# Latent attention on 96-row score products and 128-column value products, in steps of one head

## Chip, cores and metric

One core of one Trainium2 chip runs the whole program: a model of several mixer layers in fp32. The metric is the device time of one launch in microseconds. The change touches one stage of it, latent attention, and the last part of the stage that prepares its operands.

## What is computed

Sixteen heads attend from 1024 query tokens to 1280 key tokens (256 of context, 1024 of the sequence). A head's score is the sum of two products: 64 dimensions of its own (`nope`), and 32 rotated dimensions (`rope`), whose keys all heads share.

```python
def attend(qn, qr, kn, kr, v):
    s = (jnp.einsum("bqhd,bkhd->bhqk", qn, kn)
         + jnp.einsum("bqhd,bkd->bhqk", qr, kr)).astype(F32) * scale
    p = jax.nn.softmax(s, axis=-1).astype(v.dtype)
    return jnp.einsum("bhqk,bkhd->bqhd", p, v)
```

All of it is fp32. `scale` is 96 ** -0.5.

## The kernel before

`program` (L4360) runs stages one after the other, with a barrier of all engines between them. `latent_projections` (L1669) writes queries, keys, rotated parts and values to DRAM, and near its end loads the operands of the first pair of heads into buffers that are free by then (`pair0`, L4407): in its SyncE queue these are the functions at L1760 to L1782, and L1814 to L1819. The stage ends when all 17 loads (`PAIR0_LOADS`) and all stores have landed.

`latent_attention` (L2080) then works in 32 groups. A group is a pair of heads (two heads, stacked on 128 partitions) and two tiles of 128 queries, so it has four score tiles of 128 x 1280. Each engine has its own hand-written order of the group's parts, and semaphores tie them.

- TensorE, `scores` (L2233): for each of three chunks of keys (512, 512, 256), four products of 64 rows (L2245), in the upper or lower half of the array by head, then four products of 32 rows (L2251), each in a quarter of its own, added to the first. Each of the four score tiles has one PSUM bank. A chunk's products wait until VectorE has read the chunk before from the same bank.
- VectorE, `read_scores` (L2180): copies a bank to SBUF, scaled, with the running maximum; `maxima` (L2188) makes the negative maximum.
- ScalarE, `exp` (L2147): the exponential over 1280 columns in place, with its sum; one for each score tile.
- TensorE, `fill` (L2254): ten times four transposes of 128 x 128 (L2261) into a ring of three PSUM banks; ScalarE, `move` (L2152): copies each bank to SBUF (`pT`).
- TensorE, `values` (L2264): for each head ten key tiles by two query tiles, the head's 64 columns of `v` stationary and 128 columns of `pT` moving (L2272); the two query tiles go to the lower and upper 64 partitions of the output. 
- VectorE, `evacuate` (L2196), TensorE, `turn_back` (L2276, one transpose, L2278), VectorE, `normalise` (L2202).

TensorE's order in a group (L2280 to L2308): scores of the next group's chunk 0, turn back, two fills, values of the last group's second head, three fills, turn back, chunk 1, two fills, values of this group's first head, chunk 2, three fills. SyncE loads the operands of pair p when pair p - 2 is done (L2139): seven DMAs a pair.

In the trace an fp32 product has two records, a transpose has one.

Of the kernel before, what the change touches and what calls it, by code (L numbers as in the profile page):

```python
# [13 lines left out]
P = 128  # L14
# [4 lines left out]
BANK = 512  # L19
# [1646 lines left out]
PAIR0_LOADS = 17  # L1666


def latent_projections(nc, core, a, q_dram, qr_dram, k_dram, kr_dram, v_dram, hT, hT_dram, w_cq, w_cq_in, pair0, pair0_in):  # L1669
# [34 lines left out]
    with ExitStack() as mem:  # L1704
# [21 lines left out]
        with nc.Block() as block:  # L1726

            @block.sync
            def _(sp):
# [28 lines left out]
                pair_rows = lambda t: t[0:2].rearrange("h d t -> (h d) t")  # L1758

                def queries_and_keys_of_first_pair():  # L1760
                    sp.wait_ge(c_made, STEPS)
                    for k in range(BUFFERS):
                        sp.wait_ge(nope_stored[k], 16 * sum(n % BUFFERS == k for (_, g, p), n in nope_at.items() if g == 0 or (g == 1 and p == 0)))
                    sp.dma_start(pair0["q"], pair_rows(q_dram)).then_inc(pair0_in, 16)
                    sp.dma_start(pair0["k"][:, X], pair_rows(k_dram)[:, X]).then_inc(pair0_in, 16)

                def query_ropes_of_first_pair(h):
                    for k in range(2):
                        sp.wait_ge(qr_stored[k], X_TILES // 2 * 16)
                    for i in range(2):  # L1770
                        sp.dma_start(pair0["qr"][(2 * h + i) * B_ROPE:(2 * h + i + 1) * B_ROPE, :], qr_dram[h]).then_inc(pair0_in, 16)
# [44 lines left out]
                for p in range(0, PAIRS, 2):  # L1816
                    store_nope("k", 2, p, 4)
                    if p == 0:
                        sp.dma_start(pair0["k"][:, 0:CTX_TILES * P], nope[:, nope_at[("k", 2, 0)] % BUFFERS, 0:CTX_TILES * P]).then_inc(pair0_in, 16)  # L1819
# [260 lines left out]
def latent_attention(nc, core, q_dram, qr_dram, k_dram, kr_dram, v_dram, o, pair0, prefetch):  # L2080
# [5 lines left out]
    GROUPS_OF_PAIR, PAIRS = QT // 2, H // 2  # L2086
    G, FILLS, BLOCKS = PAIRS * (QT // 2), 4 * KT // 4, 4
    CHUNKS = [slice(c, min(c + BANK, K)) for c in range(0, K, BANK)]
    NC, LOADS = len(CHUNKS), 7
    TURNS = 3  # L2090
    unit = lambda h, i: 2 * h + i
    with ExitStack() as mem:
        sb = lambda n, shape: mem.enter_context(nc.sbuf_tensor(f"{name}_{n}", shape, F32))
        qT, kT, v = sb("qT", [P, 2, QT * P]), sb("kT", [P, 2, K]), sb("v", [P, 2, KT, 2 * B_V])
        qr, kr = sb("qr", [P, 2, QT * P]), sb("kr", [P, K])
        s_sb, pT, oT = sb("s", [P, 2, 4, K]), sb("pT", [P, 2, 2 * K]), sb("oT", [P, 2, P])
        smax, top, negm = sb("smax", [P, 2, 4, NC]), sb("top", [P, 2, 4]), sb("negm", [P, 2, 4])
        total, inverse = sb("total", [P, 2, 4]), sb("inverse", [P, 2, 4])
        pair_in = [nc.alloc_semaphore(f"{name}_pair_in{s}") for s in range(2)]
        pT_moved = [nc.alloc_semaphore(f"{name}_pT_moved{n}") for n in range(TURNS)]  # L2100
        s_read = [nc.alloc_semaphore(f"{name}_s_read{i}") for i in range(2)]
        kr_in, s_made, top_made, neg_made, p_made, pT_made, o_made, oT_moved, back_made, inverse_made, back_read = (
            nc.alloc_semaphore(f"{name}_{n}") for n in (
                "kr_in", "s_made", "top_made", "neg_made", "p_made", "pT_made", "o_made", "oT_moved", "back_made", "inverse_made", "back_read"))
        s_banks, pT_banks, o_banks = [core.banks(n) for n in range(4)], [core.banks(4 + n) for n in range(TURNS)], [core.banks(7)[:, n * 2 * P:(n + 1) * 2 * P] for n in range(2)]
        slot = lambda g: (g // GROUPS_OF_PAIR) % 2
        tile = lambda g: 2 * (g % GROUPS_OF_PAIR)

        def operands(g):
            s = slot(g)  # L2110
            if g < GROUPS_OF_PAIR:
                return tuple(pair0[n] for n in ("q", "k", "qr", "kr", "v"))
            return qT[:, s, :], kT[:, s, :], qr[:, s, :], kr[:, :], v[:, s, :, :]

        with nc.Block() as block:

            @block.sync
            def _(sp):
                values_of = v_dram.rearrange("(t p) n -> p t n", p=P)

                def load(p):
                    slot = p % 2
                    done = pair_in[slot]
                    both = lambda t: t[2 * p:2 * p + 2].rearrange("h d t -> (h d) t")
                    sp.dma_start(qT[:, slot, :], both(q_dram)).then_inc(done, 16)
                    sp.dma_start(kT[:, slot, :], both(k_dram)).then_inc(done, 16)
                    for h in range(2):
                        for i in range(2):
                            rows = slice(unit(h, i) * B_ROPE, (unit(h, i) + 1) * B_ROPE)
                            sp.dma_start(qr[rows, slot, :], qr_dram[2 * p + h]).then_inc(done, 16)  # L2130
                    sp.dma_start(v[:, slot, :, :], values_of[:, :, 2 * p * B_V:(2 * p + 2) * B_V]).then_inc(done, 16)

                load(1)
                for n in range(4):
                    sp.dma_start(kr[n * B_ROPE:(n + 1) * B_ROPE, :], kr_dram).then_inc(kr_in, 16)
                load(2)
                sp.wait_ge(o_made, 2 * GROUPS_OF_PAIR)
                prefetch(sp)
                for p in range(3, PAIRS):  # L2139
                    sp.wait_ge(o_made, 2 * GROUPS_OF_PAIR * (p - 1))  # L2140
# [3 lines left out]
            def _(act):  # L2144
                one_table(act)

                def exp(g, j):  # L2147
                    act.wait_ge(neg_made, 2 * g + j // 2 + 1)
                    act.activation(s_sb[:, g % 2, j, :], s_sb[:, g % 2, j, :], ACT.Exp, bias=negm[:, g % 2, j:j + 1],  # L2149
                                   accum_out=total[:, g % 2, j:j + 1]).then_inc(p_made, 1)  # L2150

                def move(g, f):  # L2152
                    h, at = f // (FILLS // 2), f % (FILLS // 2)
                    act.wait_ge(pT_made, FILLS * g + f + 1)
                    if g and at == 0:
                        act.wait_ge(o_made, 2 * (g - 1) + h + 1)
                    turn = (FILLS * g + f) % TURNS
                    act.activation(pT[:, h, at * BANK:(at + 1) * BANK], pT_banks[turn], ACT.Copy).then_inc(pT_moved[turn], 1)  # L2158
# [3 lines left out]
                for g in range(G):  # L2162
                    move(g, 0)
                    move(g, 1)
                    exp(g, 2)
                    for n in range(2, 5):
                        move(g, n)
                    exp(g, 3)
                    for n in range(5, 8):
                        move(g, n)  # L2170
                    if g + 1 < G:
                        exp(g + 1, 0)
                    move(g, 8)
                    move(g, 9)
                    if g + 1 < G:
                        exp(g + 1, 1)

            @block.vector
            def _(dve):
                def read_scores(g, c, j):  # L2180
                    if c == 0 and g >= 2:
                        dve.wait_ge(pT_made, FILLS * (g - 1))
                    dve.wait_ge(s_made, NC * g + c + 1)
                    cols = CHUNKS[c]
                    dve.tensor_scalar(s_sb[:, g % 2, j, cols], s_banks[j][:, 0:cols.stop - cols.start], SCALE, NEG, ALU.mult, ALU.max,  # L2185
                                      accum_out=smax[:, g % 2, j, c:c + 1]).then_inc(s_read[j % 2], 1)

                def maxima(g, h):  # L2188
                    rows = slice(2 * h, 2 * h + 2)
                    for i in range(2):  # L2190
                        dve.wait_ge(s_read[i], 2 * (NC * g + NC - 1) + h + 1)
                    dve.tensor_reduce(top[:, g % 2, rows], smax[:, g % 2, rows, :], mybir.AxisListType.X, ALU.max).then_inc(top_made, 1)
                    dve.wait_ge(top_made, 2 * g + h + 1)
                    dve.tensor_scalar(negm[:, g % 2, rows], top[:, g % 2, rows], -1.0, None, ALU.mult).then_inc(neg_made, 1)  # L2194

                def evacuate(g, h):  # L2196
                    dve.wait_ge(o_made, 2 * g + h + 1)
                    if g:
                        dve.wait_ge(back_made, 2 * (g - 1) + h + 1)
                    dve.tensor_copy(oT[:, h, :], o_banks[h][:, 0:P]).then_inc(oT_moved, 1)  # L2200

                def normalise(g, h):  # L2202
                    rows = slice(2 * h, 2 * h + 2)
                    head = 2 * (g // GROUPS_OF_PAIR) + h
                    dve.wait_ge(p_made, 4 * g + 2 * h + 2)
                    dve.reciprocal(inverse[:, g % 2, rows], total[:, g % 2, rows]).then_inc(inverse_made, 1)
                    dve.wait_ge(inverse_made, 2 * g + h + 1)
                    dve.wait_ge(back_made, 2 * g + h + 1)
                    dve.tensor_tensor(o[:, tile(g):tile(g) + 2, head * B_V:(head + 1) * B_V], o_banks[h][:, P:2 * P].rearrange("q (i d) -> q i d", i=2),
                                      fan(inverse[:, g % 2, rows], B_V), ALU.mult).then_inc(back_read, 1)  # L2210

                for g in range(-1, G + 1):
                    if g >= 1:
                        evacuate(g - 1, 0)
                        normalise(g - 1, 0)
# [2292 lines left out]
```

## Time and profile before

| | us |
|---|---|
| median of 3 runs (4074.6 to 4082.69) | 4081.69 |
| span of the profiled execution | 4072.7 |
| TensorE (PE) busy | 3849.9, 95% |
| TensorE weight loads (PEld) busy | 2300.5, 56% |
| VectorE (DVE) busy | 1705.5, 42% |
| ScalarE (ACT) busy | 1216.5, 30% |

The profiled execution is one run; its span reaches from its first to its last instruction. An engine's busy time is an average over all stages, each of which has its own limit. The records of matmuls are pipelined and their ends are modelled, so spacing is read from start to start. L-numbers are lines of the kernel before; names before and after the arrow are what an instruction writes and reads.

### The profile page before, as it was taken

To read this page: it belongs to the slowest core of one execution; us is meant where nothing else is said; L and a number is where in the kernel's file an instruction comes from. 1 tells how busy PE (TensorE), PEld (TensorE's weight loads), DVE (VectorE), ACT (ScalarE), POOL (GpSimd) and SP (SyncE) were. 2 spreads that over 40 slices of the span, in tenths; PEclk is the share of its full clock that TensorE was granted. 3 is DMA by queue.
4 is the path that set the end of the run, shared out by engine and by line. 5 is a ranking of instruction groups with operands and counts; after the bars stand their busy time and mean duration, and the time that the engine had idled before them with its cause. 6 is when DMAs were issued, how large, how long until landed. Compare 5 with 4: busy or idle time off the path is not lost. (4 is left out here: it accounts for less than half of the span.)

```text
span 4072.7 us, 70205 instructions
## 1 busy us (share of the span) xinstructions
PE 3849.9 (95%) x29666; PEld 2300.5 (56%) x29666; DVE 1705.5 (42%) x3625; ACT 1216.5 (30%) x2209; POOL 803.2 (20%) x491
## 2 busy tenths in 40 slices
PE   8999999989999999999998998997999988988998
PEld 3458854445456666644554446443544468888643
DVE  3346643232144444432332008225644466565422
ACT  1147731112256556411221009112200132222124
POOL 0000023400000000142000000333112126675442
PEclk9999999999999999999999999998999999999999
DMA  6000033242321010212002000111232221212301
GB/s 227 21 21 2 2 104 114 83 103 84 118 81 39 24 48 25 74 42 73 32 16 104 16 16 28 62 42 27 83 132 85 80 86 61 70 45 88 114 6 41
DMA packets 174413, 256.15 MB, mean 63 GB/s; under 512 B 50596, under 2 KB 96148, under 8 KB 174102
## 3 DMA queue, kind: packets, MB, share of 16 engines
q1 hardware_dynamic: 174104, 251.67, 17.9%
q8 instruction: 238, 3.90, 0.4%
q14 instruction: 71, 0.58, 0.0%
HBM read 189.33 MB, written 62.05 MB: 62 GB/s over the span
## 5 line engine op out<-in xcount | busy, mean ns | idle before, releaser
L2185 DVE TENSOR_SCALAR_CACHE_REDUCE la_s<-psum 128x512 f32<-128x512 f32 (+1 forms) x384 | 210.3, 598 | 192.0 <-PE psum L2251 191.8
L2158 ACT ACTIVATE la_pT<-psum 128x512 f32<-128x512 f32 x320 | 173.0, 594 | 216.8 <-PE psum L2261 216.8
L963 POOL TENSOR_TENSOR lg_seven_s<-other_columns 128x512 f32<-128x512 f32 x4 | 5.1, 1265 | 891.4 <-POOLq L112 870.9
L2149 ACT ACTIVATE la_s<-la_s,la_negm 128x1280 f32<-128x1280 f32 x128 | 174.6, 1364 | 18.6 <-DVE la_negm L2194 14.8
L270 PE MATMUL psum<-room,columns 128*128 128x512 f32 x400 | 173.4, 592 | 0.4 <-DMA room<-in_even_w_in_dram 0.4
L2261 PE MATMUL psum<-ident,la_s 128*128 128x128 f32 x1280 | 166.2, 277 | 0.1
L2261 PEld LDWEIGHTS psum<-ident,la_s 128*128 128x128 f32 x1280 | 138.9, 140 | 40.7 <-issue 35.2
L4266 PE MATMUL psum<-rs_inverse,rs_Z 64*64 64x64 f32 x2560 | 156.3, 223 | 5.7 <-DVE rs_Z L4118 2.8
L4264 PE MATMUL psum<-rs_Z,rs_inverse 64*64 64x64 f32 x2048 | 135.6, 224 | 17.3 <-DVE rs_Z L4118 16.5
L2245 PE MATMUL psum<-la_kT,la_qT 64*128 64x512 f32 (+1 forms) x672 | 143.0, 544 | 7.4 <-DVE la_s L2185 7.4
L4266 PEld LDWEIGHTS psum<-rs_inverse,rs_Z 64*64 64x64 f32 x2560 | 136.7, 139 | 7.5 <-issue 7.3
L963 POOL TENSOR_TENSOR pg_seven_s<-pg_other_pair 128x512 f32<-128x512 f32 x4 | 6.5, 1623 | 675.6 <-ACT pg_other_pair L2863 675.6
L2272 PE MATMUL psum<-la_pT,la_v 128*64 128x128 f32 x2240 | 134.6, 275 | 0.7 <-ACT la_pT L2158 0.7
L831 DVE CUSTOM_DVE_ANT_0 wa_s<-psum,window_mask_rows 128x640 f32<-128x640 f32 (+1 forms) x128 | 100.7, 787 | 71.5 <-PE psum L886 71.5
L270 PEld LDWEIGHTS psum<-room,columns 128*128 128x128 f32 x400 | 75.9, 190 | 96.4 <-issue 96.1
L4264 PEld LDWEIGHTS psum<-rs_Z,rs_inverse 64*64 64x64 f32 x2048 | 117.9, 140 | 20.2 <-issue 18.6
L2272 PEld LDWEIGHTS psum<-la_pT,la_v 128*64 128x64 f32 x2240 | 121.2, 137 | 10.1 <-issue 9.0
L963 POOL TENSOR_TENSOR wg_seven_s<-other_columns 128x512 f32<-128x512 f32 x5 | 6.3, 1269 | 591.6 <-POOLq L112 543.8
L4126 DVE TENSOR_TENSOR rs_inverse<-rs_inverse,psum 128x512 f32<-128x512 f32 (+1 forms) x160 | 101.1, 632 | 45.2 <-PE psum L4266 44.5
L789 ACT ACTIVATE wa_s<-wa_s,wa_negm 128x640 f32<-128x640 f32 (+2 forms) x160 | 117.3, 742 | 0.4 <-DVE wa_negm L834 0.3
L4251 PE MATMUL psum<-rs_inverse,rs_A 64*64 64x64 f32 x2560 | 107.2, 222 | 10.5 <-DVE rs_inverse L4112 8.8
L984 PE MATMUL psum<-rp_t,rp_seven_s 128*128 128x512 f32 x256 | 115.7, 595 | 0.0
(674 smaller groups left out, 8198.8 us busy)
## 6 DMA issues: line engine op xcount, KB each, us to landing
later_slot<-in_ada_w_dram SPq DMA_DIRECT2D x16, 1024.0 KB
rwkv_raw<-x_rows SPq DMA_DIRECT2D x64, 256.0 KB, 2.0
room<-rwkv_raw SPq DMA_DIRECT2D x32, 512.0 KB, 4.7
room<-in_even_w_in_dram SPq DMA_DIRECT2D x6, 2048.0 KB, 9.4
room<-in_odd_w_in_dram SPq DMA_DIRECT2D x6, 2048.0 KB, 12.7
ada_slots<-in_ada_w_dram SPq DMA_DIRECT2D x8, 1024.0 KB, 9.4
rwkv_raw<-room SPq DMA_DIRECT2D x16, 512.0 KB, 2.6
latent_v<-lp_v SPq DMA_DIRECT2D x10, 512.0 KB, 2.8
```

Source lines behind the costliest of these rows:

```text
L270: last = pe.matmul(out[:, c:c + w], left[:, k, :], right[:, k, c:c + w], start=(k == 0), stop=(k == kd - 1))
L789: act.activation(s_sb[:, u % 2, b, 0:n], s_sb[:, u % 2, b, 0:n], ACT.Exp, scale=SCALE, bias=negm[:, par, k:k + 1], accum_out=total[:, par, ...
L984: last = pe.matmul(bank, left[:, k, :], right[:, k, :], start=fresh and k == 0, stop=k == HK - 1, skip_group_check=True)
L2149: act.activation(s_sb[:, g % 2, j, :], s_sb[:, g % 2, j, :], ACT.Exp, bias=negm[:, g % 2, j:j + 1], accum_out=total[:, g % 2, j:j + 1]).th ...
L2158: act.activation(pT[:, h, at * BANK:(at + 1) * BANK], pT_banks[turn], ACT.Copy).then_inc(pT_moved[turn], 1)
L2185: dve.tensor_scalar(s_sb[:, g % 2, j, cols], s_banks[j][:, 0:cols.stop - cols.start], SCALE, NEG, ALU.mult, ALU.max, accum_out=smax[:, g % ...
L2245: pe.matmul(s_banks[unit(h, i)][:, 0:width], q_of[rows, queries(i)], k_of[rows, cols], start=True, stop=False)
L2261: last = pe.transpose(pT_banks[turn][:, n * P:(n + 1) * P], s_sb[:, g % 2, j, t * P:(t + 1) * P], core.ident)
L2272: last = pe.matmul(o_banks[h][i * B_V:(i + 1) * B_V, 0:P], v_of[:, t, h * B_V:(h + 1) * B_V], pT[:, h, i * K + t * P:i * K + (t + 1) * P], ...
L4251: last = pe.matmul(core.banks(2 + m % 2)[chunk(c), n * C:(n + 1) * C], A[chunk(c), 0, h, 0, :], T[chunk(c), h, :], start=True, stop=True)
L4264: pe.matmul(bank[chunk(c), n * C:(n + 1) * C], TT[chunk(c), h, :], Z[chunk(c), h, :], start=True, stop=True)
L4266: last = pe.matmul(bank[chunk(c), (GH + n) * C:(GH + n + 1) * C], Z[chunk(c), h, :], TT[chunk(c), h, :], start=True, stop=True)
```

## The change

- Operands are kept by head: `qT` and `kT` get a slot for each head of a pair, with the 64 own dimensions in partitions 0 to 63 and the 32 rotated ones in 64 to 95. The scores of a head and a query tile are then one product of 96 rows for each chunk of keys. The rotated keys are loaded once for each slot and head.
- The unit of the order is a step: one head and two query tiles, 64 of them. A step has two score tiles. Score chunks alternate between two pairs of PSUM banks, and they run two steps ahead (one group ahead before). The probabilities get three buffers of two tiles (two of four before).
- Values: `v` of both heads (128 columns) is stationary, and the two query tiles (256 columns, two runs of 128) are moving. Ten products a step, in two halves of five. The output has 128 partitions, of which the 64 of the step's head are copied out by `evacuate`.
- `turn_back` runs once for two steps: two transposes into a bank of the ring of three, which `normalise` (two multiplies) then frees.
- Loads: 7 a pair as before; for the first pair 14 instead of 17, split by head.

```diff
-PAIR0_LOADS = 17
+PAIR0_LOADS = 14
@@ latent_projections, SyncE @@
-                    sp.dma_start(pair0["q"], pair_rows(q_dram)).then_inc(pair0_in, 16)
-                    sp.dma_start(pair0["k"][:, X], pair_rows(k_dram)[:, X]).then_inc(pair0_in, 16)
+                    for h in range(2):
+                        sp.dma_start(pair0["q"][h][0:B_NOPE, :], q_dram[h]).then_inc(pair0_in, 16)
+                        sp.dma_start(pair0["k"][h][0:B_NOPE, X], k_dram[h][:, X]).then_inc(pair0_in, 16)
...
-                    for n in range(4):
-                        sp.dma_start(pair0["kr"][n * B_ROPE:(n + 1) * B_ROPE, cols], kr_dram[:, cols]).then_inc(pair0_in, 16)
+                    for h in range(2):
+                        sp.dma_start(pair0["k"][h][B_NOPE:B_QK, cols], kr_dram[:, cols]).then_inc(pair0_in, 16)
...
@@ latent_attention, ScalarE @@
+                for s in range(S):
+                    if s + 1 < S:
+                        exp(s + 1, 0)
+                    move(s, 0)
+                    move(s, 1)
+                    if s + 1 < S:
+                        exp(s + 1, 1)
+                    for f in range(2, FILLS):
+                        move(s, f)
@@ VectorE @@
+                    if ahead:
+                        read_scores(s + 2, 0)
+                    if back_at(s) is not None:
+                        normalise(back_at(s))
+                    if ahead:
+                        read_scores(s + 2, 1)
+                    if 1 <= s <= S:
+                        evacuate(s - 1)
+                    if ahead:
+                        read_scores(s + 2, 2)
+                        maxima(s + 2)
@@ TensorE @@
-                    for i in range(2):
-                        if chunk:
-                            pe.wait_ge(s_read[i], 2 * chunk)
-                        for h in range(2):
-                            rows = slice(h * B_NOPE, (h + 1) * B_NOPE)
-                            pe.matmul(s_banks[unit(h, i)][:, 0:width], q_of[rows, queries(i)], k_of[rows, cols], start=True, stop=False)
...
-                    for h in range(2):
-                        for i in range(2):
-                            rows = slice(unit(h, i) * B_ROPE, (unit(h, i) + 1) * B_ROPE)
-                            last = pe.matmul(s_banks[unit(h, i)][:, 0:width], qr_of[rows, queries(i)], kr_of[rows, cols], start=False, stop=True)
-                    last.then_inc(s_made, 1)
+                    for i in range(2):
+                        if chunk >= 2:
+                            pe.wait_ge(s_read, 2 * (chunk - 2) + i + 1)
+                        pe.matmul(score_bank(s, c, i)[:, 0:width], q_of[0:B_QK, (t + i) * P:(t + i + 1) * P], k_of[0:B_QK, cols], start=True, stop=True).then_inc(s_made, 1)
...
-                    for t in range(KT):
-                        for i in range(2):
-                            last = pe.matmul(o_banks[h][i * B_V:(i + 1) * B_V, 0:P], v_of[:, t, h * B_V:(h + 1) * B_V],
-                                             pT[:, h, i * K + t * P:i * K + (t + 1) * P], start=(t == 0), stop=(t == KT - 1))
+                    for t in tiles:
+                        last = pe.matmul(o_bank, v_of[:, t, :], pT[:, s % 2, :, t * P:(t + 1) * P], start=(t == 0), stop=(t == KT - 1), skip_group_check=True)
...
+                for s in range(S + 2):
+                    ahead, here, behind = s + 2 < S, s < S, 1 <= s <= S
+                    if back_at(s) is not None:
+                        turn_back(back_at(s))
+                    if ahead:
+                        scores(s + 2, 0)
+                    if here:
+                        fill(s, 0)
+                    if behind:
+                        values(s - 1, range(0, KT // 2))
+                    if here:
+                        fill(s, 1)
+                    if ahead:
+                        scores(s + 2, 1)
+                    if here:
+                        fill(s, 2)
+                    if behind:
+                        values(s - 1, range(KT // 2, KT))
+                    if here:
+                        fill(s, 3)
+                    if ahead:
+                        scores(s + 2, 2)
+                    if here:
+                        fill(s, 4)
```

## Rows read from the trace of the kernel before

**Rows 1.** The page: its span, and TensorE's share of it (busy us, instructions).

```profile
span 4072.7 us, 70205 instructions
PE 3849.9 (95%) x29666; PEld 2300.5 (56%) x29666; DVE 1705.5 (42%) x3625; ACT 1216.5 (30%) x2209; POOL 803.2 (20%) x491
```

**Rows 2.** Windows, mid-stage: length; PE, PEld, DVE, ACT, POOL busy; clock; DMA share, GB/s.

```profile
1400.00:1500.00 100.00, 98.38 (x951) 66.54 (x950) 47.00 (x195) 61.60 (x103) 0.00 (x0) 1.00 0.09 26
```

**Rows 3.** Waits, 1190 to 1686: who waited for whom, us, times, longest.

```profile
PE psum L2245 <- DVE la_s L2185: 7.0, 27, 0.3
```

**Rows 4.** Timeline, TensorE, one group and the next's first row: start, us, instruction.

```profile
1652.79 1.99 PE L2245 MATMUL psum<-la_kT,la_qT 64*128 64x512 f32 x8 [0.24 <-DVE la_s L2185]
1654.71 1.14 PE L2251 MATMUL psum<-la_kr,la_qr 32*128 32x512 f32 x8
1655.78 0.33 PE L2278 MATMUL psum<-ident,la_oT 128*128 128x128 f32 x1
...
1656.91 2.40 PE L2272 MATMUL psum<-la_pT,la_v 128*64 128x128 f32 x40
1659.25 1.53 PE L2261 MATMUL psum<-ident,la_s 128*128 128x128 f32 x12
1660.62 0.27 PE L2278 MATMUL psum<-ident,la_oT 128*128 128x128 f32 x1
...
1667.16 1.13 PE L2245 MATMUL psum<-la_kT,la_qT 64*128 64x256 f32 x8
...
1668.87 1.53 PE L2261 MATMUL psum<-ident,la_s 128*128 128x128 f32 x12
1670.64 1.99 PE L2245 MATMUL psum<-la_kT,la_qT 64*128 64x512 f32 x8 [0.24 <-DVE la_s L2185]
```

**Rows 5.** Timeline, TensorE: the chunk of 256 keys, 26 groups earlier.

```profile
1202.55 1.13 PE L2245 MATMUL psum<-la_kT,la_qT 64*128 64x256 f32 x8
```

**Rows 6.** Timeline, TensorE, another stage: full-array products and transposes back to back.

```profile
2836.37 0.60 PE L3609 MATMUL psum<-ident,room 128*128 128x128 f32 x4
2836.81 3.60 PE L984 MATMUL psum<-room,rp_seven_s 128*128 128x512 f32 x8
2840.25 1.88 PE L3641 MATMUL psum<-first_weights,rp_hidden 65*128 65x512 f32 x4
2841.97 0.60 PE L3609 MATMUL psum<-ident,room 128*128 128x128 f32 x4
```

**Rows 7.** Context keys (L2039): timeline, then the line's weight loads and products (ns min/median/max).

```profile
1105.50 7.07 PE L2039 MATMUL psum<-lp_cT,lp_w_k 128*128 128x256 f32 x32
...
L2039 PEld LDWEIGHTS psum<-lp_cT,lp_w_k x96: 190/190/190, 940.1 to 1112.0; 128*128 128x128 f32 x96
L2039 PE MATMUL psum<-lp_cT,lp_w_k x96: 379/592/593, 940.5 to 1112.2; 128*128 128x512 f32 x64, 128*128 128x256 f32 x32
```

**Rows 8.** Timeline, TensorE, retention: full-array products of 128 moving columns.

```profile
1948.79 1.06 PE L2505 MATMUL psum<-ret_v,ret_k_dec 128*128 128x128 f32 x8
1949.74 0.49 PE L2511 MATMUL psum<-ret_state,ret_q_decT 128*128 128x128 f32 x2
```

**Rows 9.** The page's groups: ScalarE's moves and exponentials (busy, mean ns, idle before).

```profile
L2158 ACT ACTIVATE la_pT<-psum 128x512 f32<-128x512 f32 x320 | 173.0, 594 | 216.8 <-PE psum L2261 216.8
...
L2149 ACT ACTIVATE la_s<-la_s,la_negm 128x1280 f32<-128x1280 f32 x128 | 174.6, 1364 | 18.6 <-DVE la_negm L2194 14.8
```

**Rows 10.** Timeline, TensorE: the stage's first products.

```profile
1119.09 3.78 PE L2245 MATMUL psum<-first_weights,columns 64*128 64x512 f32 x8 [6.51 <-PEq L112]
```

**Rows 11.** Windows: the first 6 us of the stage.

```profile
1119.00:1125.00 6.00, 5.80 (x16) 1.78 (x16) 0.04 (x1) 1.28 (x1) 0.00 (x0) 0.50 0.81 272
```

**Rows 12.** Timeline: the stage's last values and its last normalisation.

```profile
1700.63 2.40 PE L2272 MATMUL psum<-la_pT,la_v 128*64 128x128 f32 x40 [0.73 <-ACT la_pT L2158]
...
1703.86 0.29 DVE L2209 TENSOR_TENSOR latent_o<-psum,la_inverse 128x128 f32<-128x128 f32 x1 [0.42 <-PE psum L2278]
```

**Rows 13.** Timeline, SyncE's queue near the end of the stage before.

```profile
1109.95 1.70 SPq L1782 DMA_DIRECT2D first_weights<-latent_krT  x4
```

More of the change, by code:

```diff
@@ L2092, in latent_attention @@
+    back_at = lambda s: (s - 3) // 2 if s >= 3 and s % 2 else None
+    order = [entry for s in range(S + 2) for entry in ([("back", back_at(s))] if back_at(s) is not None else []) + ([("fill", s, f) for f in range(FILLS)] if s < S else [])]
+    ring_at = {entry: n for n, entry in enumerate(order)}
+    turn_of = lambda *entry: (ring_at[entry] % TURNS, ring_at[entry] // TURNS)
     with ExitStack() as mem:
         sb = lambda n, shape: mem.enter_context(nc.sbuf_tensor(f"{name}_{n}", shape, F32))
-        qT, kT, v = sb("qT", [P, 2, QT * P]), sb("kT", [P, 2, K]), sb("v", [P, 2, KT, 2 * B_V])
@@ L2103, in latent_attention @@
             nc.alloc_semaphore(f"{name}_{n}") for n in (
[L2104 to L2113, printed above, removed]
+                "kr_in", "s_made", "s_read", "top_made", "neg_made", "p_made", "pT_made", "o_made", "oT_moved", "back_made", "inverse_made"))
@@ L2145, in _, with exp @@
                 one_table(act)
[L2147 to L2158, printed above, removed]
+                def exp(s, i):
+                    act.wait_ge(neg_made, s + 1)
+                    if s >= 6:
+                        act.wait_ge(inverse_made, s // 2 - 2)
+                    act.activation(s_sb[:, s % SLOTS, i, :], s_sb[:, s % SLOTS, i, :], ACT.Exp, bias=negm[:, s % 2, i:i + 1],
+                                   accum_out=total[:, s // 2 % 3, i, head_of(s):head_of(s) + 1]).then_inc(p_made, 1)
@@ L2160, in _, with move @@
+                def move(s, f):
+                    act.wait_ge(pT_made, FILLS * s + f + 1)
+                    if s >= 2 and f == 0:
+                        act.wait_ge(o_made, s - 1)
+                    turn, _ = turn_of("fill", s, f)
+                    act.activation(pT[:, s % 2, :, :].rearrange("p i k -> p (i k)")[:, f * BANK:(f + 1) * BANK], pT_banks[turn], ACT.Copy).then_inc(pT_moved[turn], 1)
                 exp(0, 0)
                 exp(0, 1)
[L2162 to L2176, printed above, removed]
+                for s in range(S):
[7 more added lines that the diff above has]
+                        move(s, f)
@@ L2196, in evacuate @@
[L2196 to L2215, printed above, removed]
[L2216 to L2229 removed]
+                        dve.wait_ge(s_made, 2 * (NC * s + c) + i + 1)
@@ new lines, in _ @@
+                for s in range(2):
+                    for c in range(NC):
+                        read_scores(s, c)
+                    maxima(s)
+                for s in range(S + 2):
+                    ahead = s + 2 < S
+                    if ahead:
[9 more added lines that the diff above has]
+                        maxima(s + 2)
@@ L2276, in turn_back, with values @@
-                def turn_back(g, h):
-                    pe.wait_ge(oT_moved, 2 * g + h + 1)
-                    pe.transpose(o_banks[h][:, P:2 * P], oT[:, h, :], core.ident).then_inc(back_made, 1)
-                for g in range(-1, G + 1):
-                    ahead, here, behind = g + 1 < G, 0 <= g < G, g >= 1
+                def values(s, tiles):
+                    if tiles.start == 0:
+                        for f in range(FILLS - TURNS, FILLS):
+                            turn, turned = turn_of("fill", s, f)
+                            pe.wait_ge(pT_moved[turn], turned + 1)
+                        if s:
+                            pe.wait_ge(oT_moved, s)
+                    v_of = operands(s)[2]
+                    for t in tiles:
+                        last = pe.matmul(o_bank, v_of[:, t, :], pT[:, s % 2, :, t * P:(t + 1) * P], start=(t == 0), stop=(t == KT - 1), skip_group_check=True)
+                    if tiles.stop == KT:
+                        last.then_inc(o_made, 1)
@@ new lines, in turn_back @@
+                def turn_back(g):
+                    pe.wait_ge(oT_moved, 2 * g + 2)
+                    turn, turned = turn_of("back", g)
+                    if turned:
+                        pe.wait_ge(pT_moved[turn], turned)
+                    for i in range(2):
+                        last = pe.transpose(pT_banks[turn][:, i * P:(i + 1) * P], oT[:, g % 2, i * P:(i + 1) * P], core.ident)
+                    last.then_inc(back_made, 1)
+                for s in range(2):
+                    for c in range(NC):
+                        scores(s, c)
```

166 lines of the change are left out of this document (75 added, 91 removed).

## The prediction

> **What bounds the kernel now.** I read the page's engine lines first, to see which engine can bound at all: TensorE is busy for 95% of a 4072.7 us span [rows 1]. The change touches one stage, so everything is read there. A window in its middle shows TensorE busy 98.38 of 100 us at full granted clock, VectorE 47.00 and ScalarE 61.60 [rows 2]. The view of waits for that stretch shows what TensorE itself waits for: VectorE's reading of the scores, 7.0 us in 496 us [rows 3]. So the stage is TensorE's stream of work back to back, and the question is only how long the new stream is.
>
> The timeline of one group (two heads, two query tiles) gives the old stream, read by starts, because ends of matmuls overlap the next start [rows 4]. The period is 1670.64 - 1652.79 = 17.85 us; over 26 groups it is (1667.16 - 1202.55) / 26 = 17.87 [rows 4, 5]. Each fp32 product has two records. A score chunk of 512 keys takes 1.92 us for eight 64-row records and 1.07 for eight 32-row records, 2.99 together, and there are two of them; the chunk of 256 takes 1.71; a head's values take 2.34 for 40 records, twice; a turn back with eight transposes 1.13, twelve transposes 1.37 [rows 4]. A gap of 0.40 stands before the next group: its row names the wait for VectorE, and 1668.87 + 1.37 = 1670.24 is where the transposes would have ended.
>
> **What a full-array product costs.** The new products use 96 rows by 128 columns, and 128 rows by 128 columns. The timeline of another stage has such work back to back: eight 128-row records of 512 columns take 3.44 us (0.430 each), four 65-row records 1.72 (0.430 too), four transposes 0.44 (0.110) [rows 6]. Two things are read there. A product of 65 rows costs what one of 128 rows does, so 96 rows, which lie between, cost 0.430 as well. And changing between products and transposes in groups of four costs nothing visible. For 256 moving columns the row is the context keys' product: 32 records in 7.07 us, the last one lasting 0.379, so (7.07 - 0.38) / 31 = 0.216 each, with the 190 ns weight loads hidden [rows 7].
>
> Against this stand the tiled records of today: 64 rows by 512 columns at 1.92 / 8 = 0.240, 32 rows at 0.134, values of 128 moving columns at 0.0585 [rows 4]. They are well below the full-array prices (0.430 for 512 columns, about half of 0.216 for 128), because two or four of them lie in the array at once. The change gives this up.
>
> **The change part by part.**
>
> Scores. Removed per group: 2 x 2.99 + 1.71 = 7.69 us. Added per step of one head: two chunks of 512 by two tiles by two records, 8 x 0.430 = 3.44, and 4 x 0.216 = 0.86 for the chunk of 256; 4.30 a step, 8.60 a group. Fewer instructions (12 products a group where there were 24), yet 0.91 us more.
>
> Values. Removed: 2 x 2.34 = 4.68. Added per step: ten products of 256 moving columns, 20 records x 0.216 = 4.32; 8.64 a group. That is 3.96 more. The stationary operand now has both heads' 128 columns and only 64 rows of the result are read, so half of the work is thrown away, where before two column tiles ran side by side. The moving operand is now two runs of 128, 5120 bytes apart; no row shows such a read for a product. Bounds: none cheaper than 0.216, since the same number of columns goes through; at worst two separate products of 128, 2 x 0.95 / 8 = 0.238 [rows 8]. I take 0.216, the row with the same count, and keep 1280 x 0.022 = 28 us for the range.
>
> Transposes. Their number stays: 40 for the probabilities and 2 for the turn back. In full-array company they take 0.110 each: 4.62 a group. Today they take 17.85 - 7.69 - 4.68 - 0.40 = 5.08, as they pay for the changes of tiling around them.
>
> The wait. TensorE's 0.40 a group goes: scores had one bank for each head and tile, so a new chunk waited for the reading of the last one; now chunks alternate between two pairs of banks and the chunk before last is what must be read. What is late next: nothing that I find. VectorE and ScalarE do the same reads, exponentials and moves (8.4 and 11.0 us a group from 47.00 and 61.60 per 100 us), and the group grows longer. The tightest place is the values of a step, which wait for its last move of 0.594; behind the last transposes TensorE has first 1.72 us of the next scores and 0.44 of transposes. Next is exp of 1.364 on ScalarE, which stands ahead of the moves of a step; the third transposed bank of that step is wanted only after 2.2 us of values and 1.7 of scores [rows 9]. The normalisation now reads a bank of the ring, which is wanted again three entries later, again behind values. Each of these covers is over 1 us.
>
> Sum per group: 8.60 + 8.64 + 4.62 = 21.86 against 17.85: +4.01, and 32 groups give +128.3.
>
> The Trainium skill speaks for this change in one place: "TensorEngine Tiling (Array Packing)", Key Properties, says that changing the tiling mode drains the engine, and the new stage has no such changes. The rows say what that can be worth. With perfect sharing today's records would take 16 x 0.215 + 16 x 0.1075 + 8 x 0.108 + 8 x 0.054 for scores (6.46), 80 x 0.054 for values (4.32) and 4.62 for transposes: 15.40. The group takes 17.45 without its wait, so all changes together cost at most 2.05 us, or 66 us in the stage, and this is already inside the sum. The lost sharing is 21.86 - 15.40 = 6.46 us a group. So the drain is there, and is a third of what is given up.
>
> Start and end of the stage. It runs from 1119.09 to 1703.86 + 0.29 = 1704.15, 585.1 us [rows 10, 12]. 32 x 17.85 = 571.2 leaves 13.9 for start and end. The first 5.8 us of products run at a granted clock of 0.50, the lower of its two levels (1.2 GHz), after the 6.51 us idle before the stage [rows 10, 11]; that costs 2.9 and stays. The rest of the 13.9 is mostly the first group, where TensorE waited for reading with nothing else to do. The new start lays six chunks ahead of the loop in two pairs of banks, 8.6 us of products against less than a whole group's 8.4 us of VectorE work, and the first exponential ends before the first transposes: I count no wait. The end has a wait for the last move, 0.73 today, kept at 0.7, and 1.1 from the last product to the last normalisation, to which the second transpose and the second multiply add 0.3 [rows 12]. New stage: 32 x 21.86 + 2.9 + 0.7 + 1.4 = 704.5, against 585.1: **+119.4 us**.
>
> DMAs. The first pair's loads become 14 where there were 17: four loads instead of two for queries and keys, two for four in the query ropes, four for eight in the key ropes, two for one in the context keys. The part that stands ahead of the stage's last stores is the key ropes, four issues in 1.70 us, of which two go, and one issue is added behind them [rows 13]. The stage's end could come 0.4 us earlier or, if the 64-partition loads land later, about as much later; counted at nothing, 1 us each way. Each later pair still takes seven loads, all issued over 60 us before their use.
>
> **Rivals.**
> - Waits come back. If every step, not every group, leaves TensorE 0.40 us short (a move stuck behind an exponential, or the ring of three with the turn back in it), 64 x 0.40 = 26 us come on top: 4227. For it: ScalarE's order has exp ahead of the moves, and values need all five moves. Against it: the covers above.
> - The two-run moving operand costs as two products: +28, so 4229. Nothing in the trace speaks for it but the missing row.
> - The other side: products of values are bound by their number and not by their columns. Then a 256-column record costs what a 128-column record costs today, 0.0585, the group takes 21.86 - 40 x (0.216 - 0.0585) = 15.56, and the time is 4201 - 1280 x 0.1575 = 3999, faster than before. It decides from a record of 0.123 us down (0.216 - 119.4 / 1280). Against it stands the row of 256 moving columns at 0.216 [rows 7], for it only that the trace has no such product with this stationary operand.
>
> **How the numbers follow.** The profiled execution has a span of 4072.7 us; the median of the runs is 4081.7, 9.0 above it, which is what lies around the span. The forecast is 4081.7 + 119.4 = 4201. Its chance is 0.78, with 4190 to 4212 as its own range (cold start, start and end, DMAs, 0.003 us in a record's price). Waits 0.10, two runs 0.07, number-bound 0.04, and 0.01 for something that cancels the loss. The range reaches over the two slower rivals: 4190 to 4230. About 0.2% (8 us) is what a measurement can tell from no change; slower 0.95, same 0.01, faster 0.04.
>
> **What would show it.** In the profile after: score records of 512 columns 0.430 us apart and value records 0.216 apart; four transposes in 0.44; a period of 10.9 us a step; TensorE waiting for no engine between the first transposes and the last step; VectorE's and ScalarE's busy time in the stage as before, a fifth thinner per us. I am wrong if the value records stand closer than 0.123 us, or if rows of TensorE name ScalarE or VectorE as what ended an idle time in every step. Other stages should keep their lengths within a microsecond.

## The result, and the profile after

The changed kernel takes 4199.2 us (median; 4195.1 to 4201.1) where the kernel before takes 4081.0 in the same runs: the ratio is 1.0294, 95% interval 1.0282 to 1.0306. The change makes the kernel slower by about 118 us. The profiled execution has a span of 4193.3 us, 120.6 more than before.

The page after, its span and its engines' busy time (to be held against [rows 1]):

```profile
span 4193.3 us, 66127 instructions
PE 3985.1 (95%) x27618; PEld 2443.2 (58%) x27618; DVE 1739.1 (41%) x3593; ACT 1233.7 (29%) x2209; POOL 802.5 (19%) x491
```

TensorE has 2048 records fewer and is busy 135.2 us longer. VectorE and ScalarE have 34 and 17 us more; they bound nothing here, and the last part says where most of it stands.

The mid-stage window, which answers to [rows 2]: length, then busy time of PE, PEld, DVE, ACT and POOL, granted clock, DMA share and GB/s.

```profile
1400.00:1500.00 100.00, 100.00 (x486) 74.39 (x485) 42.02 (x147) 51.80 (x83) 0.00 (x0) 1.00 0.13 32
```

TensorE has no idle time left and half as many records (486 for 951). So the new stage does better at keeping TensorE fed, and still takes longer.

The timeline of TensorE over two steps (one group's work), which answers to [rows 4]:

```profile
1505.05 0.38 PE L2278 MATMUL psum<-ident,la_oT 128*128 128x128 f32 x2
1505.27 1.88 PE L2247 MATMUL psum<-la_kT,la_qT 96*128 96x512 f32 x4
1506.99 0.60 PE L2256 MATMUL psum<-ident,la_s 128*128 128x128 f32 x4
1507.43 2.32 PE L2268 MATMUL psum<-la_pT,la_v 128*128 128x256 f32 x10
1509.59 0.60 PE L2256 MATMUL psum<-ident,la_s 128*128 128x128 f32 x4
1510.02 1.88 PE L2247 MATMUL psum<-la_kT,la_qT 96*128 96x512 f32 x4
1511.74 0.60 PE L2256 MATMUL psum<-ident,la_s 128*128 128x128 f32 x4
1512.18 2.33 PE L2268 MATMUL psum<-la_pT,la_v 128*128 128x256 f32 x10
1514.34 0.60 PE L2256 MATMUL psum<-ident,la_s 128*128 128x128 f32 x4
1514.78 1.03 PE L2247 MATMUL psum<-la_kT,la_qT 96*128 96x256 f32 x4
1515.64 0.60 PE L2256 MATMUL psum<-ident,la_s 128*128 128x128 f32 x4
1516.08 1.88 PE L2247 MATMUL psum<-la_kT,la_qT 96*128 96x512 f32 x4
...
1526.90 0.38 PE L2278 MATMUL psum<-ident,la_oT 128*128 128x128 f32 x2
1527.12 1.88 PE L2247 MATMUL psum<-la_kT,la_qT 96*128 96x512 f32 x4
```

Read by starts: 1527.12 - 1505.27 = 21.85 us for two steps, where a group took 17.85. Four score records of 512 columns take 1.72 (0.430 each), ten value records of 256 columns 2.16 (0.216 each), four transposes 0.43 to 0.44. Each of these is the price read beforehand in other stages [rows 6, 7].

### The profile page after: what moved, and what is told of

It is laid out like the page before. It is cut to its first block and busy times, and to the rows that moved or that the text cites. A ratio compares the mean times of both kernels' runs of the same rounds, so it can differ in the third digit from the quotient of the medians.

```text
span 4193.3 us, 66127 instructions
## 1 busy us (share of the span) xinstructions
PE 3985.1 (95%) x27618; PEld 2443.2 (58%) x27618; DVE 1739.1 (41%) x3593; ACT 1233.7 (29%) x2209; POOL 802.5 (19%) x491
## 5 line engine op out<-in xcount | busy, mean ns | idle before, releaser
L2186 DVE TENSOR_SCALAR_CACHE_REDUCE la_s<-psum 128x512 f32<-128x512 f32 (+1 forms) x384 | 231.1, 603 | 280.0 <-PE psum L2247 275.5
L2164 ACT ACTIVATE la_pT<-psum 128x512 f32<-128x512 f32 x320 | 190.5, 597 | 327.5 <-PE psum L2256 327.4
L2247 PE MATMUL psum<-la_kT,la_qT 96*128 96x512 f32 (+1 forms) x672 | 268.5, 522 | 0.0
L2268 PE MATMUL psum<-la_pT,la_v 128*128 128x256 f32 x1120 | 260.4, 380 | 1.5 <-ACT la_pT L2164 1.4
L2268 PEld LDWEIGHTS psum<-la_pT,la_v 128*128 128x128 f32 x1120 | 204.3, 190 | 25.0 <-issue 1.8
L2256 PEld LDWEIGHTS psum<-ident,la_s 128*128 128x128 f32 x1280 | 159.8, 141 | 84.7 <-issue 65.7
L2256 PE MATMUL psum<-ident,la_s 128*128 128x128 f32 x1280 | 191.4, 273 | 0.1
L2247 PEld LDWEIGHTS psum<-la_kT,la_qT 96*128 96x128 f32 x672 | 114.2, 190 | 56.8 <-issue 47.1
## 6 DMA issues: line engine op xcount, KB each, us to landing
room<-in_odd_w_in_dram SPq DMA_DIRECT2D x6, 2048.0 KB, 12.8
```

The costliest lines, as they stand in the source:

```text
L2164: act.activation(pT[:, s % 2, :, :].rearrange("p i k -> p (i k)")[:, f * BANK:(f + 1) * BANK], pT_banks[turn], ACT.Copy).then_inc(pT_moved ...
L2186: dve.tensor_scalar(s_sb[:, s % SLOTS, i, cols], score_bank(s, c, i)[:, 0:cols.stop - cols.start], SCALE, NEG, ALU.mult, ALU.max, accum_ou ...
L2247: pe.matmul(score_bank(s, c, i)[:, 0:width], q_of[0:B_QK, (t + i) * P:(t + i + 1) * P], k_of[0:B_QK, cols], start=True, stop=True).then_in ...
L2256: last = pe.transpose(pT_banks[turn][:, n * P:(n + 1) * P], s_sb[:, s % SLOTS, i, t * P:(t + 1) * P], core.ident)
L2268: last = pe.matmul(o_bank, v_of[:, t, :], pT[:, s % 2, :, t * P:(t + 1) * P], start=(t == 0), stop=(t == KT - 1), skip_group_check=True)
```

## Experiments

The theory: today's tiled products are cheap because two or four of them lie in the array at once, and a record's price is its moving columns, divided by how many share the array. The change gives the sharing up. The rivals of this theory: records are paid by number; the waste of half the stationary columns is what costs; the loss is in the scores or the new order; changes of tiling are what tiled products really cost. "Before" in ratios is the kernel before on the same chip.

### Only the values back on two column tiles

```diff
-                        last = pe.matmul(o_bank, v_of[:, t, :], pT[:, s % 2, :, t * P:(t + 1) * P], start=(t == 0), stop=(t == KT - 1), skip_group_check=True)
+                        for i in range(2):
+                            last = pe.matmul(o_bank[i * B_V:(i + 1) * B_V, 0:P], v_of[:, t, head_of(s) * B_V:(head_of(s) + 1) * B_V],
+                                             pT[:, s % 2, i, t * P:(t + 1) * P], start=(t == 0), stop=(t == KT - 1), skip_group_check=True)
```

`evacuate` then copies all 128 partitions, and `normalise` takes one head at a time.

> The changed kernel with the values put back on two column tiles (64 stationary columns, two products of 128 moving side by side); scores stay at 96 rows. Sharing theory (what the change costs is that two tiles no longer lie in the array at once): a step's values fall from 4.32 to about 2.34 us plus some 0.3 us for each of the four blocks a group that now change the tiling, so the group takes about 18.6 instead of 21.85 us and the time is 4085 to 4100. Rival (the loss sits in the scores or in the new order, not in the values): less than half of the 119 us comes back, over 4140.

Measured: 4100.6 us, ratio 1.0054 (1.0038 to 1.0069) where the full change had 1.0294. That is 0.6 us above the range expected. So four fifths of the loss come back with the values. TensorE's timeline, with the first rows of three steps:

```profile
1501.42 1.88 PE L2247 MATMUL psum<-la_kT,la_qT 96*128 96x512 f32 x4
...
1510.91 1.88 PE L2247 MATMUL psum<-la_kT,la_qT 96*128 96x512 f32 x4
1512.63 0.60 PE L2256 MATMUL psum<-ident,la_s 128*128 128x128 f32 x4
1513.17 1.31 PE L2269 MATMUL psum<-la_pT,la_v 128*64 128x128 f32 x20
1514.41 0.66 PE L2256 MATMUL psum<-ident,la_s 128*128 128x128 f32 x4
1514.90 1.88 PE L2247 MATMUL psum<-la_kT,la_qT 96*128 96x512 f32 x4
...
1520.20 1.88 PE L2247 MATMUL psum<-la_kT,la_qT 96*128 96x512 f32 x4
```

Half a step's values take 1.24 us (20 records) where they took 2.16 (10 records). The transposes ahead take 0.54 and those behind 0.49, where both took 0.44: 0.15 us. Another 0.15 stands inside the block: its pairs follow each other every 0.109 us, which makes 1.09 for ten pairs, and only the first and the last pair take longer. Two steps take 1520.20 - 1501.42 = 18.78 us (18.6 expected), 0.93 more than a group before. That remainder is 0.91 for the scores, 0.28 for the values (four blocks at 1.24 where there were two at 2.34) and 0.14 for the transposes beside them, less the gap of 0.40.

### Half the stationary columns, no second tile

```diff
-                        last = pe.matmul(o_bank, v_of[:, t, :], pT[:, s % 2, :, t * P:(t + 1) * P], start=(t == 0), stop=(t == KT - 1), skip_group_check=True)
+                        rows = slice(head_of(s) * B_V, (head_of(s) + 1) * B_V)
+                        last = pe.matmul(o_bank[rows, :], v_of[:, t, rows], pT[:, s % 2, :, t * P:(t + 1) * P], start=(t == 0), stop=(t == KT - 1), skip_group_check=True)
```

> The changed kernel with only the step's own 64 columns of v stationary, still 256 moving, so that half of the array's work is dropped and no second tile stands beside it. Sharing theory: the record costs what its moving columns cost, 0.216 us, and four blocks a group change the tiling: 4199 plus 0 to 36 us, so 4199 to 4235. Rival (the waste is what costs: half the columns of work, half the time): 64 x 2.16 = 138 us less, 4061.

Measured: 4233.3 us, ratio 1.0383 (1.0364 to 1.0402), 0.0089 above the changed kernel's, or 36 us. The timeline:

```profile
1504.43 0.60 PE L2256 MATMUL psum<-ident,la_s 128*128 128x128 f32 x4
1504.96 2.37 PE L2269 MATMUL psum<-la_pT,la_v 128*64 128x256 f32 x10
1507.27 0.66 PE L2256 MATMUL psum<-ident,la_s 128*128 128x128 f32 x4
1507.76 1.88 PE L2247 MATMUL psum<-la_kT,la_qT 96*128 96x512 f32 x4
```

Half of the work is gone and nothing is gained: the ten records take 2.31 us instead of 2.16. It is not the wasted half that costs, but that nothing else uses it. This run also prices a stay in the column tiling alone. A block costs 0.53 - 0.44 ahead, 2.31 - 2.16 inside and 0.49 - 0.44 behind, 0.29 us; 128 blocks make 37 us, as measured. Inside, the surplus stands at the two ends: from start to start the first record takes 0.27 us, the eight after it 0.215 to 0.217, the last 0.31.

### The kernel before without sharing among its values

```diff
-                            last = pe.matmul(o_banks[h][i * B_V:(i + 1) * B_V, 0:P], v_of[:, t, h * B_V:(h + 1) * B_V],
+                            up = i if t == 0 else 0
+                            last = pe.matmul(o_banks[h][up * B_V:(up + 1) * B_V, 0:P], v_of[:, t, h * B_V:(h + 1) * B_V],
```

> The kernel before, with the second query tile's value products, from the second key tile on, written to the first's column tile, so that nine of ten pairs can't lie side by side (the second tile's result is then not what the model wants). Number and shape of products and changes of tiling stay. Sharing theory: a head's values go from 2.34 to 0.23 + 36 x 0.108 + 0.2 = 4.3 us, 64 times: 4081 + 126 = 4207. Number-bound theory (0.0585 us is what a record costs): no change, 4081.

Measured: 4202.4 us, ratio 1.0307 (1.0288 to 1.0326), which is 127 us where 126 were expected: the whole size of the change's loss, with the same number, shapes and order of products as before. (The kernel leaves out the second query tile's own sum.) The value row answers to that of [rows 4]:

```profile
1503.49 4.36 PE L2273 MATMUL psum<-la_pT,la_v 128*64 128x128 f32 x40
1507.78 1.53 PE L2261 MATMUL psum<-ident,la_s 128*128 128x128 f32 x12
```

40 records in 4.29 us where 2.34 stood, and a record follows every 0.109 us where a pair did. A price by number of records is excluded: the number did not change.

### The kernel before without sharing among its 64-row scores

```diff
-                            rows = slice(h * B_NOPE, (h + 1) * B_NOPE)
+                            rows = slice(0, B_NOPE)
```

> The kernel before, with the 64-row products of both heads taken from partitions 0 to 63, so that two of them can't lie side by side (the second head's scores are then not its own). Number and shape of products stay. Sharing theory: a 64-row record of 512 columns goes from 0.240 to 0.430 us, of 256 columns from 0.133 to 0.216; per group 2 x 8 x 0.19 + 8 x 0.083 = 3.7 us, 32 times: about 118 us more than before, ratio 1.029. Number-bound theory: no change.

Measured: 4236.2 us, ratio 1.0385 (1.0366 to 1.0404), 157 us, more than the 118 expected. (The kernel leaves out the second head's own scores.) The timeline of a chunk of 256 and the next of 512, then a row of the stage's start, and two windows (columns as above) at the end of the slow start:

```profile
1501.31 1.99 PE L2245 MATMUL psum<-la_kT,la_qT 64*128 64x256 f32 x8
1503.23 0.71 PE L2251 MATMUL psum<-la_kr,la_qr 32*128 32x256 f32 x8
...
1505.65 3.70 PE L2245 MATMUL psum<-la_kT,la_qT 64*128 64x512 f32 x8 [0.24 <-DVE la_s L2185]
1509.28 1.14 PE L2251 MATMUL psum<-la_kr,la_qr 32*128 32x512 f32 x8
...
1161.14 3.70 PE L2245 MATMUL psum<-first_weights,columns 64*128 64x512 f32 x8
...
1148.00:1161.00 13.00, 13.00 (x36) 6.84 (x36) 3.08 (x12) 4.90 (x9) 0.00 (x0) 0.51 0.00 0
1161.00:1170.00 9.00, 9.00 (x70) 5.47 (x69) 2.53 (x8) 3.89 (x8) 0.00 (x0) 1.00 0.00 0
```

Eight records of 512 columns take 3.63 us where 1.92 stood, and eight of 256 take 1.92 where 1.06 stood. Read one by one, lone records start 0.429 or 0.430 us apart, the full-array price, except at the two ends of the block: the first takes 0.53 and the last 0.52. So a lone 64-row product gains nothing, and a block pays 0.19 us on top where the tiling changes, the same for both lengths. The shared block paid this too: 1.92 is four pairs at 0.430 and 0.20. Here the expectation was off: its price of a shared record, 0.240, had the changes of tiling in it, and without them it is 0.215. The two lengths give 2 x 1.71 + 0.86 = 4.28 us a group where 3.7 was expected, 137 in 32.

The expectation had also left the start out, which holds some 12 of the other 20 us. From the first product at 1120.03 to 1161 us TensorE is granted half its clock, even in the last 13 us of this, in which it is busy throughout. Before, the half clock ended after 6 us [rows 11] and came back for a short stretch (0.66 from 1135 to 1140 us). The stage reaches the row at 1161.14 after 41.1 us, and the same row of the kernel before comes after 1142.56 - 1119.09 = 23.5; of the 17.6 us between them the lone products explain 6.0 at full clock (three blocks of 1.71 and one of 0.86). The rest is not in the stage: what follows it takes 2382.0 us in this profile for 2368.6 before, though nothing there was changed.

### Value products of 128 moving columns, no column tiles

```diff
-                        last = pe.matmul(o_bank, v_of[:, t, :], pT[:, s % 2, :, t * P:(t + 1) * P], start=(t == 0), stop=(t == KT - 1), skip_group_check=True)
+                        for i in range(2):
+                            last = pe.matmul(o_bank[:, i * P:(i + 1) * P], v_of[:, t, :], pT[:, s % 2, i, t * P:(t + 1) * P],
+                                             start=(t == 0 and i == 0), stop=(t == KT - 1), skip_group_check=True)
```

> The changed kernel with each value product of 256 moving columns cut into two of 128, stationary operand still 128 columns, no column tiles. By the row of such products in the stage of retention (0.119 us a record) a step's values take 4.8 instead of 4.32 us: up to 28 us over the changed kernel, ratio to before 1.029 to 1.036. Rival: the 190 ns weight load of 128 columns can't hide behind 107 ns of columns and sets the pace: 40 x 0.190 = 7.6 us a step, 210 us more, ratio 1.08.

Measured: 4212.2 us, ratio 1.0326 (1.0306 to 1.0346), 13 us more than the changed kernel, half of the 28 that were the upper end. The timeline, then the line's weight loads (ns, minimum, median, maximum):

```profile
1503.06 2.40 PE L2269 MATMUL psum<-la_pT,la_v 128*128 128x128 f32 x20
1505.30 0.60 PE L2256 MATMUL psum<-ident,la_s 128*128 128x128 f32 x4
...
L2269 PEld LDWEIGHTS psum<-la_pT,la_v x2240: 186/192/192, 1226.3 to 1831.0; 128*128 128x128 f32 x187
```

Twenty records take 2.24 us, 0.112 each, for 2.16 in ten: 10 us over 128 half steps. A weight load is recorded at 192 ns, and still a record follows every 112: the recorded length of a load is no bound on the pace.

### VectorE's read order, in the kernel before

TensorE's one wait in the steady state of the kernel before (a gap of 0.40 us a group) goes with the change. It can also be taken away alone:

```diff
-                        for h in range(2):
-                            for i in range(2):
-                                read_scores(g + 1, 2, unit(h, i))
-                            maxima(g + 1, h)
+                        for j in (0, 2, 1, 3):
+                            read_scores(g + 1, 2, j)
+                        for h in range(2):
+                            maxima(g + 1, h)
```

> The kernel before, with VectorE reading the four banks of the third chunk in the order in which TensorE wants them back (0, 2, 1, 3) and both maxima after them. If TensorE's 0.40 us a group is this wait alone, it goes: 31 x 0.3 to 0.4 = 9 to 12 us less, 4069 to 4072, ratio 0.997. Rival: the first maximum comes 0.7 us later, so do the exponentials, and the transposes wait for them: within 3 us of 4081 or above.

Measured: 4068.9 us for 4075.8, ratio 0.9978 (0.9969 to 0.9987): the medians are 6.9 us apart, where 9 to 12 were expected; the interval of the ratio reaches from 5 to 13. TensorE's rows at the start of two groups, and who waited for the later maximum (us, times, longest):

```profile
1500.06 1.99 PE L2245 MATMUL psum<-la_kT,la_qT 64*128 64x512 f32 x8
...
1516.14 1.53 PE L2261 MATMUL psum<-ident,la_s 128*128 128x128 f32 x12
1517.60 1.99 PE L2245 MATMUL psum<-la_kT,la_qT 64*128 64x512 f32 x8
...
ACT la_s L2149 <- DVE la_negm L2194: 16.7, 27, 0.6
```

From the transposes to the next scores it is 1.46 us where it was 1.77 [rows 4], and no wait stands in the row: the period is 1517.60 - 1500.06 = 17.54, which is 0.31 less. The other 0.09 of the gap was no wait: it stays, as it does in front of every tiled block behind transposes. In its profile the stage is 12.8 us shorter (572.3 for 585.1), more than the medians show. ScalarE now waits 0.6 us a group for the maximum, and TensorE does not feel it.

### The same, with the first pair's loads behind a store

```diff
                                 values_of_first_pair()
-                                key_ropes_of_first_pair(X, X_TILES)
...
                         sp.dma_start(kr_dram[:, TILES[i] * P:(TILES[i] + 1) * P], krT[:, i % 2, :]).then_inc(kr_stored[i % 2], 16)
+                        if s == STEPS:
+                            key_ropes_of_first_pair(X, X_TILES)
```

> The kernel before with the read order of e4, and with the first pair's four loads of rotated sequence keys issued behind the store of the last rotated context keys instead of ahead of it. If these issues (2.04 us) hold the store back, and the second four loads wait for it to land, TensorE's idle time before the stage falls from 5.6 to 6.5 us to about 4.6; the time is that of e4 less 1 to 2, ratio 0.9975. Rival: the queue only shifts and the idle time stays at 5.6 or more.

Measured: 4070.2 us against 4079.4, ratio 0.9974 (0.9963 to 0.9984), the lowest ratio of all, though not told apart from the run with the read order alone. TensorE's first row in the stage:

```profile
1118.27 3.78 PE L2246 MATMUL psum<-first_weights,columns 64*128 64x512 f32 x8 [4.32 <-PEq L112]
```

The idle time before the stage is 4.32 us. In the four profiles with the old order of issues it is 6.51, 6.25, 5.96 and 5.62; in those of the changed kernel and its three variants, with fewer issues, 4.59, 4.68, 4.57 and 4.48. So the queue position of those issues is worth 1.3 to 2.2 us of idle time in single profiles; no median shows it apart.

## Why the prediction was right, point by point

The forecast was 4201 and 119 us slower; measured are 4199.2 and 118. The mechanism holds. That the number is met within 2 us is partly luck: the stage was summed 1.4 us too short, the idle time ahead of it 1.9 too long, and what follows the stage differs by up to 13 us between profiles.

- **TensorE bounds the stage, before and after.** Right. After the change it is busy 100.00 of 100 us.
- **Full-array prices.** 0.430 for 96 rows by 512 columns, 0.216 for 256 columns, 0.110 for a transpose, nothing between kinds: all met. The group was summed at 21.86 and takes 21.85.
- **The two-run moving operand.** The row was missing; the lower bound was right, 0.216. The upper bound (0.238 by [rows 8]) was also too high for what it stood for: two separate products cost 2 x 0.112 here, so the rival was worth 13 us as measured, not 28.
- **Sharing is what is given up.** Right, and shown from both sides: taken from the values alone in the kernel before, it costs as much as the whole change; given back to the values in the changed kernel, four fifths of the loss go. The rival that records are paid by number is excluded.
- **The drain.** The prediction allowed changes of tiling at most 2.05 us a group by subtraction, a third of the lost sharing, and the runs put them about there. The run with half the columns prices one stay in the column tiling at 0.29 us, of which the trace shows 0.14 in the transposes around it and 0.15 at the ends of the block. The Trainium skill's sentence, that a change of mode drains the engine ("TensorEngine Tiling (Array Packing)", Key Properties), thus agrees with the trace. An estimate for the old group, from [rows 4] and the price by columns: 0.41 for each chunk of scores (0.20 in its 64-row block, 0.21 in its 32-row block), 0.16 for each head's values, 0.55 in the transposes beside them, which makes 2.1 us for twelve changes.
- **The wait.** It was 0.31 us and not 0.40, as the run with the new read order shows; 0.09 of the gap belongs to the changes of tiling. The sum is not touched, since both go.
- **No new waits in the steady state.** Right: each cover held, and the window of the changed kernel shows TensorE without idle time.
- **Start and end of the stage.** The stage was summed at 704.5 and takes 705.9 (1115.99 to 1821.86). The start costs 2.76 (12 records in 7.06 us for 4.30) where 2.9 was counted. The end was mis-sized: with no scores left to cover the moves, the values of the last three steps wait for them (0.45, 0.25 and 0.94 us), not only those of the last. The rows are TensorE's and VectorE's timeline at both ends.

```profile
1115.99 7.22 PE L2247 MATMUL psum<-first_weights,columns 96*128 96x512 f32 x12 [4.59 <-PEq L112]
1123.05 4.46 PE L2247 MATMUL psum<-first_weights,other_columns 96*128 96x512 f32 x12
...
1801.17 2.40 PE L2268 MATMUL psum<-la_pT,la_v 128*128 128x256 f32 x10 [0.45 <-ACT la_pT L2164]
...
1807.82 0.63 PE L2256 MATMUL psum<-ident,la_s 128*128 128x128 f32 x4
1808.51 2.40 PE L2268 MATMUL psum<-la_pT,la_v 128*128 128x256 f32 x10
...
1815.75 4.56 PE L2268 MATMUL psum<-la_pT,la_v 128*128 128x256 f32 x20 [0.94 <-ACT la_pT L2164]
...
1821.37 0.49 DVE L2213 TENSOR_TENSOR latent_o<-psum,la_inverse 128x128 f32<-128x128 f32 x2 [0.39 <-PE psum L2278]
```

- **DMAs counted at nothing.** This term was put at nothing, 1 us each way, and is outside that bound in the profiles: TensorE's idle time before the stage fell from 6.51 to 4.59. I looked at the issues in front of the last stores and not at the four in front of the store of rotated context keys, for whose landing the second four then wait. The run with the moved loads bears this out: the idle time falls there too, with all eight issues left.
- **Other stages keep their lengths.** From the end of the stage to the end of the kernel the profiled execution takes 2371.4 us for 2368.6 before, 2.9 more, where the prediction asked for 1 at most. No instruction there changed, and I do not put it down to the change: over the nine profiles this stretch takes 2368.6 to 2382.0, so a single profile can't decide such a bound. The scan alone, from its first product to its last of one kind, runs from 489 to 501 us over the nine profiles, with no order by kernel.
- **VectorE's and ScalarE's busy time in the stage.** Not as before. VectorE's copy of the output takes 0.42 us on 64 partitions by 256 columns where it took 0.29 on 128 by 128, 27.0 us in all for 18.7. The rest is mostly the count: the 320 moves last 0.594 and 0.597 us each, so about 190 us in both kernels, but are busy 173.0 before and 190.5 after: busy time counts a moment once, and before some of them overlap in the trace. VectorE's reads differ in the same way. Per 100 us the two engines have 42.02 for 47.00 and 51.80 for 61.60, a ninth and a sixth less and not a fifth. TensorE never waits for it in the window.

In the profiled executions the stage starts 3.1 us earlier (1115.99 for 1119.09; 1.9 of it is the shorter idle time), lasts 120.8 longer (705.9 for 585.1), and what follows it takes 2.9 longer: 120.6, the difference of the spans.

## What to carry to other kernels

Fewer and fuller matmul instructions are no gain by themselves: count moving columns divided by the products that lie in the array together, from start to start, and compare that sum before and after. A product with few rows or few columns is cheap only with a neighbour; alone it costs what a full one does. Where a profile shows one short wait in an otherwise full engine, first try the order of the engine that is waited for: here a new order of four reads gained 0.2%, and the rebuilt stage lost 2.9%. And before a price per record is taken from a short block, its two ends are to be read apart from its middle: 0.240 us a record was 0.215 and a change of tiling at each end.

## What the runs showed of the hardware

- A lone 64-row record of 512 columns costs the full-array price, 0.429 to 0.430 us. What its block pays on top, 0.19 us, stands at the block's ends, and is the same for 256 columns.
- Going into a column tiling and out again costs 0.29 us around ten lone records of 256 columns, and 0.30 around twenty shared ones of 128.
- A weight load recorded at 192 ns did not keep records from following every 112 ns.
- The granted clock stayed at half (1.2 GHz) through 13 us in which TensorE is recorded as busy throughout, with lone 64-row products (7.1 us), 32-row products (2.0) and transposes (4.1), after waits of 1.4 to 1.7 us. The changed kernel, which ran full-array products without a wait after its own pause of 4.59 us, had 0.98 in the window from 1121 to 1130 us. The kernel before has the same waits of 1.4 to 1.7 us between its shared products, and from 1125 to 1135 us it was granted 0.99 with TensorE busy 5.38 of 10 us. So the waits alone do not make the difference; what does was not tried.
